# Differential attention of layer 1: the scores of a head pair's block moved between the transposes and the value products of an earlier one, and the memory projections' evictions moved behind the weights' copy

**Profile.** How to read it: one execution, slowest core, us unless ns; L and a number is a source line. 1 busy time by engine, 2 the same in 40 slices (tenths; PEclk the granted TensorE clock), 3 DMA queues, 4 the chain that set the end, 5 groups by cost and what they waited for, 6 DMA issues and landing times.

```text
span 1091.9 us, 15870 instructions
## 1 busy us (share of the span) xinstructions
PE 988.2 (91%) x6306; PEld 687.9 (63%) x6306; DVE 346.0 (32%) x719; ACT 343.5 (31%) x598; POOL 305.6 (28%) x293
## 2 busy tenths in 40 slices
PE   5999997998989999988799998899889997998994
PEld 4987964787755555544399775479756554455452
DVE  3251434123273333322410133421355332133134
ACT  5645312455521111111355433454541110011012
POOL 3865622662500000000187500275521000000000
PEclk9999999899989999999999999999998999999898
DMA  9992622342448999999986423243084999799740
GB/s 339 394 253 78 231 78 95 136 155 77 182 204 365 424 428 423 426 423 423 395 300 200 172 77 128 104 154 131 30 326 169 425 424 425 309 426 425 296 187 39
DMA packets 54677, 280.45 MB, mean 257 GB/s; under 512 B 2472, under 2 KB 3504, under 8 KB 38064
## 3 DMA queue, kind: packets, MB, share of 16 engines
q1 hardware_dynamic: 53088, 276.55, 64.7%
q10 hardware_dynamic: 1488, 2.48, 0.6%
HBM read 275.62 MB, written 1.06 MB: 253 GB/s over the span
## 4 chain that ended last, share of the span: by engine, by line
PE 73%; DMA 13%; DVE 6%; ACT 4%; issue 2%; SPq 1%; POOL 0%; DVEq 0%; ACTq 0%
PE ps L1453 22%; PE ps L1714 17%; DMA ring<-in_moe_w 11%; PE ps L1740 9%; PE ps L1469 5%; PE ps L1474 4%; PE ps L1749 2%; PE ps L1659 1%; PE ps L1501 1%; PE ps L1519 1%; PE ps L1646 1%; PE ps L1425 1%; PE ps L1698 1%; SPq L521 1%; PE ps L1703 1%
## 5 line engine op out<-in xcount | busy, mean ns | idle before, releaser
L652 POOL TENSOR_TENSOR arena_r<-ring,arena_r 128x512 fp32r<-128x512 f32 x112 | 145.4, 1307 | 200.8 <-ACT arena_r L702 194.7
L1714 PE MATMUL ps<-ring,arena 128*64 128x256 f32 x1536 | 178.9, 387 | 15.6 <-DMA ring<-in_moe_w 15.6
L1714 PEld LDWEIGHTS ps<-ring,arena 128*64 128x64 f32 x1536 | 110.6, 139 | 83.7 <-issue 34.1
L615 POOL COPY arena<-arena 128x256 f32 x64 | 23.9, 400 | 422.5 <-PE ps L1714 308.4
L652 POOL TENSOR_TENSOR vmem_r<-ring,kmem_r 128x512 fp32r<-128x512 f32 x80 | 106.4, 1344 | 79.6 <-ACT kmem_r L702 75.2
L1740 PE MATMUL ps<-ring,xs 128*64 128x512 f32 x384 | 89.4, 608 | 8.2 <-DVE xs L1315 4.5
L1329 DVE SCALAR_TENSOR_TENSOR hT_r<-ps,st,hT_r 64x512 fp32r<-64x512 f32 x64 | 48.0, 750 | 136.6 <-ACT hT_r L916 135.6
L702 ACT ACTIVATE arena_r<-ring 128x512 fp32r<-128x512 f32 x112 | 68.7, 630 | 67.0 <-PE ps L1453 66.9
L923 ACT ACTIVATE xs<-ps 128x256 f32<-128x256 f32 x32 | 12.3, 383 | 222.9 <-PE ps L1714 222.8
L1453 PE MATMUL ps<-arena_r,hT_r 128*128 128x512 f32 x256 | 71.7, 400 | 2.2 <-issue 2.2
L702 ACT ACTIVATE kmem_r<-ring 128x512 fp32r<-128x512 f32 x80 | 49.3, 629 | 57.2 <-PE ps L1453 57.0
(11 more groups left out here) (298 smaller groups left out, 1468.2 us busy)
## 6 DMA issues: line engine op xcount, KB each, us to landing
ring<-in_moe_w SPq DMA_DIRECT2D x66, 2048.0 KB, 18.3
spare<-in_moe_w SPq DMA_DIRECT2D x10, 2048.0 KB, 16.5
arena<-in_moe_w SPq DMA_DIRECT2D x10, 2048.0 KB, 21.0
extra<-in_moe_w SPq DMA_DIRECT2D x10, 2048.0 KB, 21.9
ring<-in_xa_wkv SPq DMA_DIRECT2D x8, 2048.0 KB, 11.4
ring<-in_even_w_in SPq DMA_DIRECT2D x6, 2048.0 KB, 20.6
ring<-in_odd_w_qkv SPq DMA_DIRECT2D x6, 2048.0 KB, 23.7
ring<-in_xa_wq SPq DMA_DIRECT2D x4, 2048.0 KB, 9.0
```

The costliest lines, as they stand in the source:

```text
L615: g_.tensor_copy(hsel[:, k, (e % 2) * CAP:(e % 2 + 1) * CAP], hd[:, k, bass.ds(at, CAP)]).then_inc(hsel_ready, 1)
L652: g_.tensor_tensor(lo, ring[:, slot(L, u), k * 512:(k + 1) * 512], hi.bitcast(F32), ALU.subtract).then_inc(piece_lo, 1)
L1714: ins = t.matmul(bank(to)[64 * c:64 * c + 64, r * S:(r + 1) * S], tokens[:, k, :], w[:, k, c, :], start=(k == 0), stop=(k == KD - 1))
```

**Starting point.**

| | us |
|---|---|
| median of 3 runs | 1095.29 |
| lowest, highest | 1094.08, 1095.31 |
| profiled execution | 1093.68 |
| its span, first to last instruction | 1091.9 |

**Reference program.**

```
def diff_attention(h, w_qkv, w_out, lq1, lk1, lq2, lk2, subln_g, rel_bias, lam_init):
    q, k, v = jnp.split(h @ w_qkv, 3, axis=-1)       # 8 heads, two maps of 64 each; v: 128 per head
    def block(args):                                  # 128 queries at a time
        s = jnp.einsum('bhmqd,bhmkd->bhmqk', qblk, kt).astype(f32) * scale + bias[None, :, None]
        s = jnp.where(rel >= 0, s, NEG_BIG)
        p = jax.nn.softmax(s, axis=-1)
        a = p[:, :, 0] - lam * p[:, :, 1]
        return jnp.einsum('bhqk,bhkv->bhqv', a.astype(vt.dtype), vt)
    ...
    o = rms_norm(o, subln_g) * (1.0 - lam_init)
    return o.reshape(B, S, DA_HEADS * DA_VDIM) @ w_out
```

**Modification.** PE issues the scores two steps ahead: scores of 0 and 1 stand ahead of the loop, and in step j, behind the transposes and ahead of the wait for the weights' copy, stand the scores of step j+2. ACT's eviction of a memory unit moves from ahead of the weights' copy to between the weights' copy and the outputs' copy of the same step. DVE's loop is written another way.

```diff
@@ ACT, back(j), j = the step
                     own.inc(s.activation(aTD[:, :, 0:i + 1, :], bank(6)[:, 0:2 * P * (i + 1)].rearrange(
                         "p (h a b) -> p h a b", h=2, b=P), ACT.Copy), dat_read)
+                    if j % 2 == 1 and j < DH - 1:
+                        read_memory(6 + j // 2)
                     act.wait_ge(do_done, j + 1)
@@ ACT, the loop over steps
-                    if j % 2 == 0 and j >= 2:
-                        read_memory(6 + j // 2 - 1)
                     if j >= 1:
                         back(j - 1)
@@ DVE
                 front(0)
-                for j in range(DH):
+                front(1)
+                back(0)
+                for j in range(1, DH):
                     if j + 1 < DH:
-                        if j >= 1:
-                            dve.wait_ge(dat_done, j)
+                        dve.wait_ge(dat_done, j)
                         front(j + 1)
                     back(j)
@@ PE
                 scores(0)
+                scores(1)
                 for j in range(DH):
                     hp, i = j // 2, j % 2
 
                     if j + 1 < DH:
-                        scores(j + 1)
                         unit(1, 6 + j // 2, memT, j < 4, part=i)
                     pe.wait_ge(da_ready, 2 * j + 2)
@@
                     ins.then_inc(dat_done, 1)
+                    if j + 2 < DH:
+                        scores(j + 2)
                     pe.wait_ge(dat_read, j + 1)
```

**Estimate beforehand.** PE bounds the kernel (busy 91% of the span), so time is won where it stands still. Three odd steps at 1.32 and three even at 0.65 us give 5.9 us, from 1095.29 to 1089.4 us; range 1087.3 to 1092.5.

**After the run.** Run time went down by 0.62%.

| | before | after |
|---|---|---|
| median, 12 runs each | 1094.68 | 1086.41 |
| lowest, highest | 1089.48, 1096.57 | 1083.02, 1092.27 |
| span of the profiled execution | 1091.9 | 1082.8 |

The ratio after to before is 0.9938, with a 95% interval of 0.992 to 0.9956: faster by 6.8 us, between 4.8 and 8.8. The ratio is that of the means, 1086.70 to 1093.49.

A forecast was written before the change was run, and what follows sets the result against it.

The forecast's parts named there:

- The waits: Value products' waits for ACT's weights' copy in layer 1: fall from eight with 6.1 us to two with 1.2 us.
- The lengths of the new sequences: PE, transposes to projection, steps 0 to 5: 2.60 us against 3.92 in odd steps, 1.49 against 2.14 in even.
- The estimate by full ends: If scores and value products start at the full end of the group before on PE, the gain is 5.0 us.
- The sum: Three odd steps at 1.32 us and three even steps at 0.65 us give 5.9 us gained on PE.
- the upper bound of 6.3: Gain in steps 0 to 5 if scores follow transposes as closely as transposes follow each other: 6.3 us.
- What the copy and the eviction cost: ACT, odd steps: copy covered by scores with 0.32 us to spare; eviction hidden, its move worth 0.17 of 1.32 us.
- The chain to step 7: DVE's back of step 7 ahead of that step's transposes: 1.35 us to spare, getting 1.0 us looser.
- Behind the stage: All after the stage moves forward with PE; experts' weights' waits keep 9.9 us, so the gain arrives whole.
- B: Behind the stage, one more clock fall costs 2.3 us, leaving 3.6 us gained, 1091.7 us; chance 0.12.
- A: The copy starts behind the scores, not beside them: gain 2.0 us, time 1093.3 us; chance 0.07.
- C: Slower: new clock falls behind PE waits near 2 us; three cancel the gain, four make 1098.6 us; chance 0.03.
- the range's lower end of 1087.3: Forecast range 1087.3 to 1092.5 us, to hold eight in ten; a median of runs can lie 1.2 us off.

The follow-up runs named there:

- the filling by the projection: Changed kernel with one (even) or two (odd steps) products of the next projection half in the wait, scores behind value products; ratio 0.9934, stage 68.32 us.

**Why the prediction was right, and where its sum was short.**

*The waits.* Right. Six of eight waits are gone, and 1.2 us in steps 6 and 7 are left, as said.

*The lengths of the new sequences.* Right to 0.01 us: 1.50 against 1.49 forecast in even steps, 2.59 against 2.60 in odd ones. The unseen neighbourhood, scores behind transposes, took 635.91 - 635.38 = 0.53 us, as the row of value products and scores had it. The estimate by full ends, 2.74 and 1.64 us, was too long.

*The sum.* Short by one term: 5.9 forecast, 6.51 measured in the stage, above the upper bound of 6.3. (That bound was itself added up too low: scores 0.09 us closer to the transposes make 0.74 us in an even step and not 0.69, and so 6.4.) The measured time can't show this, since its interval of 4.8 to 8.8 us holds 5.9 as well as 6.5; the trace does. The step that failed is the one that put value products ahead of the projection and took their length from step 7 (1.00 us), but left the projection at its old length. The projection's halves became 7.01 - 6.91 = 0.10 us shorter, six times 0.10 is 0.6 us, and 5.9 + 0.6 is 6.5. What the runs showed in its place is that a group behind a change of rows starts without weights loaded ahead. The number of such changes stayed at two in a step, and there the prediction stopped counting; but the value products, which had started cold (without weights loaded ahead) behind their wait, now take one of the two changes upon them, so a step has two cold starts where it had three. The weight loads of both kernels show it, and so does the filling by the projection, where the 0.10 us did not come. The row to see this stood in step 7: the half from 691.67, behind value products, has a length of 7.03 us, and the half of the same shape behind scores has 7.13.

*What the copy and the eviction cost.* Right: the copy was covered with 0.36 us to spare (0.32 forecast), and the eviction was hidden. The prediction gave the eviction's move 0.17 us of an odd step's 1.32; the experiment without it has 2.75 - 2.59 = 0.16.

*The chain to step 7.* Right in kind: it gained 0.90 us of slack, where 1.0 was forecast.

*Behind the stage.* The gain arrived. The weights' waits were 10.4 us against 9.9, but the half microsecond only took back what PE had won on the way to them: the profiles are 7.40 us apart ahead of the experts (820.29 and 812.89) and 7.52 behind the first of these waits (937.38 and 929.86). Among the experts PE had one fall of the clock fewer in the changed kernel's profiled execution. So B's mechanism exists and had the other sign there. That the medians lie 8.3 us apart and the means 6.8 comes from the runs before, of which eight lie at 1093.81 to 1096.57 us and four at 1089.48 to 1090.05. A is refuted: the copy started beside the scores. C did not come: its places are the waits near 2 us between the stage and the experts, and there the two profiles stay 7.4 us apart throughout, so no fall was added. One argument against C was wrong, though, that falls don't come and go by the handful. Of the changed kernel's twelve runs the fastest, 1083.02 us, had a mean granted clock of 0.977 and the slowest, 1092.27 us, one of 0.965. One instruction stream loses several microseconds more or less to the clock, and three runs within 1.2 us of each other did not show it.

*The forecast time.* In the ratio 0.9946 was forecast and 0.9938 measured; from the median of 1095.29 that the forecast started from, this is 1088.5 us, inside the range. The median of the twelve runs themselves, 1086.41 us, lies 0.9 us below the range's lower end of 1087.3. That end was set too high: it allowed 1.2 us for the spread of a median, from three runs, where single runs of one kernel spread over 7 to 9 us.

**What to carry to other kernels.**

Where PE waits for a copy of its own output, put between the two any work that is already released; read the copy's release time and the filler's length from the trace, and fill to that time and no further, since the excess keeps back what hangs on the waiting group (0.17 us here, 78.17 against 78.00). Of two groups that change places, recount the cold starts on both sides of each, those behind a wait and those behind a change of contracted rows, and take the length of every neighbour from a row with the same predecessor, not only with the same follower. Two edits that attack one wait don't add: here 6.0 and 1.4 us alone made 6.5 together.

**What the runs showed of the hardware.**

A change from 128 contracted rows to 64 and back costs 0.39 us for both ways together in fp32 (seven places, two kernels), spread over the matmuls ahead (0.09), between (0.19) and behind (0.11). It goes with weight loads that don't start ahead of their matmuls. A group behind a semaphore wait starts without loads ahead too, so a change of rows put where a wait was adds no cold start: the projection half behind value products took 6.91 us, behind scores 7.01. ACT reads one PSUM bank at full speed while PE writes two others: the copy took 0.60 us beside the scores and 0.59 before. The first scores of the same instruction stream started between 616.77 and 620.36 us in the ten profiled executions, whatever the edit behind them, so a single span can't tell an edit of 3 us; the stage's length, from start to start, was the same to 0.01 us where the edit was the same.
